# A reordered load and compute front for a two-layer decoder trunk, with zero matmuls ahead of two products

**Trace summary.** One profiled execution on the slowest core, in us unless ns is written; L12 is line 12 of the kernel. 1 busy time (PEld: TensorE's weight loads), 2 busy tenths in 40 slices (PEclk: granted clock), 3 DMA queues, 4 the chain that ended last, 5 costly groups with the idle time before them and its releaser, 6 DMA issues.

```text
span 1602.5 us, 17550 instructions
## 1 busy us (share of the span) xinstructions
PE 1499.9 (94%) x7059; PEld 1237.7 (77%) x7060; DVE 1328.7 (83%) x1206; ACT 991.7 (62%) x893; POOL 46.0 (3%) x46
## 2 busy tenths in 40 slices
PE   2897999998999789999999999999999999999995
PEld 2675778887777667888888888888888888888884
DVE  6885698776887779889888898888888888988997
ACT  2544443344474437777777777777777777777772
POOL 0000030000200003000000000000000000000000
PEclk9998999999999979999999999999999999999998
DMA  9882678884556338999999999999999999999991
GB/s 344 308 320 84 206 233 320 305 287 163 190 191 229 110 133 324 357 363 382 375 352 352 363 352 349 372 344 362 365 345 361 359 356 354 355 364 349 365 361 45
DMA packets 163163, 482.65 MB, mean 301 GB/s; under 512 B 8844, under 2 KB 10988, under 8 KB 163076
## 3 DMA queue, kind: packets, MB, share of 16 engines
q1 hardware_dynamic: 160612, 477.23, 81.5%
q10 hardware_dynamic: 2464, 4.23, 0.8%
HBM read 480.38 MB, written 1.05 MB: 300 GB/s over the span
## 4 chain that ended last, share of the span: by engine, by line
PE 55%; DVE 6%; issue 1%; ACT 1%; DVEq 0%; ACTq 0%
PE bank L1044 17%; PE bank L1046 17%; PE bank L1045 17%; DVE w_lo L1654 4%; PE bank L1117 1%; ACT w_hi L622 1%; PE bank L1441 1%; PE bank L1447 0%; DVE tok L2233 0%; PE bank L1448 0%; DVE hf_lo L1922 0%; DVE stat L1765 0%; DVE y_t L1758 0%; DVE y_t L1745 0%; DVE arena L2171 0%
## 5 line engine op out<-in xcount | busy, mean ns | idle before, releaser
L1654 DVE TENSOR_TENSOR w_lo<-raw,w_hi 128x2048 fp32r<-128x2048 f32 x405 | 929.9, 2324 | 109.9 <-ACT w_hi L622 87.3
L622 ACT ACTIVATE w_hi<-raw 128x2048 fp32r<-128x2048 f32 x336 | 639.6, 1918 | 164.8 <-PE bank L1046 164.8
L1044 PE MATMUL bank<-w_hi,l_hi 128*128 128x512 f32 (+1 forms) x1376 | 547.4, 398 | 31.4 <-DVE l_lo L1711 12.0
L1046 PE MATMUL bank<-w_hi,l_lo 128*128 128x512 f32 (+1 forms) x1376 | 538.2, 391 | 0.0
L1045 PE MATMUL bank<-w_lo,l_hi 128*128 128x512 f32 (+1 forms) x1376 | 537.6, 391 | 0.0
L1044 PEld LDWEIGHTS bank<-w_hi,l_hi 128*128 128x128 f32 x1376 | 261.7, 190 | 88.4 <-issue 26.9
L1046 PEld LDWEIGHTS bank<-w_hi,l_lo 128*128 128x128 f32 x1376 | 261.5, 190 | 55.4
L1045 PEld LDWEIGHTS bank<-w_lo,l_hi 128*128 128x128 f32 x1376 | 262.1, 191 | 51.5 <-issue 0.2
L1044 PE MATMUL bank<-w_hi,hf_hi 128*128 128x512 f32 x528 | 207.9, 394 | 3.7 <-DVE hf_lo L1922 3.0
L1046 PE MATMUL bank<-w_hi,hf_lo 128*128 128x512 f32 x528 | 205.9, 390 | 0.0
L1045 PE MATMUL bank<-w_lo,hf_hi 128*128 128x512 f32 x528 | 205.6, 389 | 0.0
(11 more groups left out here) (256 smaller groups left out, 799.4 us busy)
## 6 DMA issues: line engine op xcount, KB each, us to landing
raw<-in_moe_w_gate SPq DMA_DIRECT2D x112, 1024.0 KB, 7.4
raw<-in_moe_w_up SPq DMA_DIRECT2D x112, 1024.0 KB, 7.2
raw<-in_moe_w_down SPq DMA_DIRECT2D x112, 1024.0 KB, 7.3
raw<-in_ada_w SPq DMA_DIRECT2D x48, 1024.0 KB, 6.6
raw<-in_rec_w_in SPq DMA_DIRECT2D x16, 1024.0 KB, 5.5
raw<-in_attn_w_in SPq DMA_DIRECT2D x12, 1024.0 KB, 7.7
raw<-in_ffn_w_gate SPq DMA_DIRECT2D x11, 1024.0 KB, 5.2
raw<-in_ffn_w_up SPq DMA_DIRECT2D x11, 1024.0 KB, 5.6
```

What stands on the lines that cost most here:

```text
L622: act.activation(w_hi[:, m % SPLITS, :], raw[:, raw_i % SLOTS, :], ACT.Copy).then_inc(hi_ready, 1)
L1044: pe.matmul(dst, hi, w_hi_k, start=start, stop=False)
L1046: return pe.matmul(dst, lo, w_hi_k, start=False, stop=stop)
L1654: dve.tensor_tensor(w_lo[:, m % SPLITS, 0:n], raw[:, raw_i % SLOTS, 0:n], w_hi[:, m % SPLITS, 0:n].bitcast(F32), ALU.subtract).then_inc(ra ...
```

**Timings so far.**

| | before |
|---|---|
| median of 3 runs | 1606.08 us (1597.51 to 1607.53) |
| profiled execution: its time, its span | 1604.49 us, 1602.5 us |
| TensorE busy (weight loads beside it) | 1499.9 us, 94% (1237.7 us, 77%) |
| VectorE busy | 1328.7 us, 83% |
| ScalarE busy | 991.7 us, 62% |
| bytes moved | 482.65 MB, mean 301 GB/s |
| mean granted TensorE clock | 0.979 of full speed |
| TensorE's waits in the first 130 us | for VectorE's acc (the ada sums) 13.5 us, for x 7.6 us, for VectorE's w_lo 6.7 us |
| TensorE's waits at 530 to 600 us | for VectorE's l_lo twice: 5.6 us (L1711), 3.7 us (L2215) |

**Computes.**

```python
mods = jnp.einsum('bd,ldm->lbm', jax.nn.silu(c), ada_w) + ada_b[:, None, :]   # c (1,1024), ada_w (2,1024,6144)
for i in range(DEPTH):                                  # DEPTH = 2, x is (1, 256, 1024) f32
    shift_m, scale_m, gate_m, shift_f, scale_f, gate_f = jnp.split(mods[i][:, None, :], 6, axis=-1)
    j = i // 2
    u = x * (1.0 + scale_m) + shift_m
    if i % N_MIXERS == 0:
        y = moba_mixer(u, positions, attn_w_in[j], attn_w_out[j])       # q, k, v = u @ w_in; rotary; attention; w_out
    else:
        y = hgrn2_mixer(u, rec_w_in[j], rec_lb_logits, i, rec_norm_w[j], rec_w_out[j])
    x = layer_norm(ALPHA * x + (1.0 + gate_m) * y, ln_g[i, 0], ln_b[i, 0])
    u = x * (1.0 + scale_f) + shift_f
    if i % 2 == 0:
        y = swiglu(u, ffn_w_gate[j], ffn_w_up[j], ffn_w_down[j])        # d_ff 2816
    else:
        y = moe_swiglu(u, router_w[j], moe_w_gate[j], moe_w_up[j], moe_w_down[j])   # top 2 of 8, d_ff 3584
    x = layer_norm(ALPHA * x + (1.0 + gate_f) * y, ln_g[i, 1], ln_b[i, 1])
```

**Modification.** The first 36 parts have a new order (FRONT): the units ada 0 and ada 2, that is the first halves of shift and scale, come ahead, and then the first halves of the contraction of the three first weight units, between them ada 1 and 3, and their second halves after those. x comes as two tiles. The first three projections are made half by half, into the banks of Y_B and two pair banks, so that the first halves need only the first half of the left operand. The later ada parts are interleaved with the projections; unit 9 is read behind the attention, with the fold that uses it. `warm_up` multiplies by a column of zeros: six matmuls into a bank that the next product overwrites, ahead of the first weight product, and eight ahead of the second half of the first expert's gather. In the recurrence the low parts of the second output projection's weights are made behind the gated heads instead of ahead of them, those of the last recurrence unit and two more at head 3, and GpSimd's second whole_x waits for other semaphores. Left out below: semaphore declarations, bookkeeping of counts, ScalarE's side of the new order behind the modulation, and PAIR_AT.

```diff
@@ -91,7 +89,17 @@
-RAW = [(u, h) for u in plan_stream() for h in range(parts_of(u))]
+FRONT = [(("ada", 0), 0), (("ada", 0), 1), (("ada", 2), 0), (("ada", 2), 1),
+         (("qkv", 0), 0), (("ada", 1), 0), (("qkv", 1), 0), (("ada", 1), 1),
+         (("qkv", 2), 0), (("ada", 3), 0), (("ada", 3), 1), (("qkv", 0), 1), (("qkv", 1), 1), (("qkv", 2), 1),
+         (("ada", 4), 0), (("qkv", 3), 0), (("ada", 4), 1), (("qkv", 3), 1),
+         (("ada", 5), 0), (("qkv", 4), 0), (("ada", 5), 1), (("qkv", 4), 1),
+         (("ada", 6), 0), (("qkv", 5), 0), (("ada", 6), 1), (("qkv", 5), 1),
+         (("ada", 7), 0), (("ada", 7), 1), (("wo", 0), 0), (("ada", 8), 0), (("ada", 8), 1),
+         (("wo", 0), 1), (("wo", 1), 0), (("wo", 1), 1), (("ada", 9), 0), (("ada", 9), 1)]
+X_BEHIND = {(("ada", 2), 1): 0, (("qkv", 0), 0): 1}
+ADA_ORDER = [0, 2, 1, 3] + list(range(4, DEPTH * ADA_UNITS))
+RAW = FRONT + [(u, h) for u in plan_stream() for h in range(parts_of(u))]
@@ -510,8 +527,9 @@
                 src, n = raw_source(unit, h)
                 dst = raw[:, i % SLOTS, 0:n].rearrange("p (k n) -> p k n", k=src.shape[1])
                 sp.dma_start(dst, src).then_inc(raw_filled[i % SLOTS], 16)
-                if i == 1:
-                    sp.dma_start(x_t[:], x[0].rearrange("(t p) d -> p t d", p=P)).then_inc(x_loaded, 16)
+                if (unit, h) in X_BEHIND:
+                    t = X_BEHIND[unit, h]
+                    sp.dma_start(x_t[:, t, :], x[0, t * P:(t + 1) * P, :]).then_inc(x_loaded[t], 16)
             def expert_weights(p):
@@ -593,7 +611,7 @@
                     pool.tensor_tensor(out[:, t, :], out[:, t, :], rows[1], ALU.add).then_inc(x_whole, 1)
             whole_x(0, x_t, early_rows, [(gate_full, NT)] * NT)
-            whole_x(1, x_t, early_rows, [(zturn_full, zturn(2, NT - 1, 1))] * NT)
+            whole_x(1, x_t, early_rows, [(l_lo_ready, 12), (recturn_read, 7)])
             pool.wait_ge(gcum_ready, 1)
@@ -699,37 +717,59 @@
                 act.activation(stat[:, t, 14:15], stat[:, t, 13:14], ACT.Sqrt).then_inc(std_ready, 1)
-            splits.ahead(("qkv", 0), 0)
+            def modulate_x(t, half):
+                if half == 0:
+                    b, read = pair_take(), pair_free
+                else:
+                    act.wait_ge(xturn_full, t + 1)
+                    b, read = TURN_B, xturn_read
+                ks, ts = slice(4 * half, 4 * half + 4), slice(t * P, (t + 1) * P)
+                for j in range(4):
+                    k = 4 * half + j
+                    ins = act.activation(big_a[:, k, ts], b[:, j * P:(j + 1) * P], ACT.Identity,
+                                         scale=modc[:, 0, KD + k:KD + k + 1], bias=modc[:, 0, k:k + 1])
+                ins.then_inc(read, 1)
+                act.wait_ge(read, t + 1)
+                act.activation(l_hi[:, ks, ts], big_a[:, ks, ts], ACT.Copy).then_inc(l_hi_ready, 1)
+            splits.upto(SPLIT_AT[("qkv", 0), 0])
+            act.wait_ge(ada_cols_read, 2)
+            for t in range(NT):
+                modulate_x(t, 0)
+            splits.upto(SPLIT_AT[("qkv", 1), 1])
             act.wait_ge(ada_cols_read, 4)
             for t in range(NT):
-                for half in range(2):
-                    split_left(t, half, lambda k: dict(func=ACT.Identity, scale=modc[:, 0, KD + k:KD + k + 1],
-                                                       bias=modc[:, 0, k:k + 1]))
-            splits.ahead(("qkv", 0), 2)
+                modulate_x(t, 1)
+            splits.upto(SPLIT_AT[("qkv", 2), 1])
             act.wait_ge(angles_ready, 1)
             act.activation(ang[:, 2:4], ang[:, 2:4], ACT.Sin).then_inc(sincos_ready, 1)
             act.wait_ge(lb_logits_ready, 1)
@@ -1112,6 +1153,11 @@
                                        whi[:, k, hs], wlo[:, k, hs], start=False, stop=(k == 1))
                 return ins
+            def warm_up(dst, n):
+                for _ in range(n):
+                    pe.matmul(dst[:], ident_b[:], future[:, 0:1].to_broadcast([P, W]), start=True, stop=True)
             def turn_four(dst, ins_of):
                 for j in range(4):
                     ins = pe.transpose(dst[:, j * P:(j + 1) * P], ins_of(j), ident[:])
@@ -1159,25 +1210,40 @@
             pe.transpose(SMALL_B[:, KD:3 * KD], lb_rows, ident[0:2 * KD, 0:2 * KD])
             pe.transpose(SMALL_B[:, 2 * P:2 * P + 4 * DEPTH * KD], ln_rows_in, ident[0:4 * DEPTH * KD, 0:4 * DEPTH * KD])
             pe.transpose(SMALL_B[:, 3 * KD:4 * KD], nw_rows, ident[0:KD, 0:KD]).then_inc(rows_turned, 1)
-            pe.wait_ge(x_loaded, 16)
-            turn_x([0])
             pe.wait_ge(c_ready, 1)
             pe.wait_ge(rows_read, 1)
-            for a in range(4):
-                add_partitions(a)
-            turn_x([1])
+            add_partitions(0)
+            turn_x(0)
+            add_partitions(2)
+            turn_x(1)
+            turn_rest_of_x(0)
+            warm_up(Y_B[3], 6)
             def project_qkv(u):
                 for t in range(NT):
                     product(claim(), ("qkv", u), t).then_inc(pair_full, 1)
-            for u in range(5):
-                project_qkv(u)
-                if u >= 1:
-                    add_partitions(3 + u)
+            for u in range(2):
+                for t in range(NT):
+                    half_product(Y_B[2 * u + t], ("qkv", u), t, 0)
+            add_partitions(1)
+            k_banks = []
+            for t in range(NT):
+                k_banks.append(claim())
+                half_product(k_banks[t], ("qkv", 2), t, 0)
+                if t == 0:
+                    add_partitions(3)
+            turn_rest_of_x(1)
+            for u in range(2):
+                for t in range(NT):
+                    half_product(Y_B[2 * u + t], ("qkv", u), t, 1).then_inc(qk_full, 1)
+            for t in range(NT):
+                half_product(k_banks[t], ("qkv", 2), t, 1).then_inc(pair_full, 1)
+            project_qkv(3)
+            add_partitions(4)
+            project_qkv(4)
+            add_partitions(5)
             pe.wait_ge(rotated, NT)
             def turn_heads(first_column):
@@ -1224,6 +1290,7 @@
             pe.wait_ge(head_free, NH)
             for u in range(2):
                 product(Y_B[u], ("wo", u), 0).then_inc(y_full, 1)
+                add_partitions(8 + u)
             product(Y_B[2], ("wo", 0), 1).then_inc(y_full, 1)
             half_product(Y_B[3], ("wo", 1), 1, 0)
             turn_z(1, 0)
@@ -1467,10 +1534,11 @@
                     pe.matmul(places[1], before[:], mask[1], start=False, stop=True).then_inc(places_full, 1)
                     pe.matmul(totals, ones[:], mask[0], start=True, stop=False)
                     pe.matmul(totals, ones[:], mask[1], start=False, stop=True).then_inc(totals_full, 1)
+                    pe.wait_ge(pair_free, PAIR_AT["turn_put2"])
+                    warm_up(GATE_B, 8)
                     pe.wait_ge(me["picks_ready"], 2)
                     for half in range(2):
                         first_gather(1, half).then_inc(me["pick_full"], 1)
-                    pe.wait_ge(pair_free, PAIR_AT["turn_put2"])
                 else:
                     pe.wait_ge(me["picks_ready"], 1)
@@ -1790,14 +1858,29 @@
                                              in1=late_rows[1][:, hs], op0=ALU.mult, op1=ALU.add).then_inc(z_ready, 1)
             dve.wait_ge(consts_ready, 1)
-            for a in range(4):
-                for h in range(2):
-                    ada_part(a, h)
+            def low(u, h, unit="qkv"):
+                splits.upto(SPLIT_AT[(unit, u), h])
+            ada_part(0, 0)
+            ada_part(0, 1)
+            ada_part(2, 0)
+            ada_read(0)
+            ada_part(2, 1)
+            ada_read(2)
+            low(0, 0)
+            left_low(0, 0, 1)
+            ada_part(1, 0)
+            left_low(1, 0, 2)
+            low(1, 0)
+            ada_part(1, 1)
+            low(2, 0)
+            ada_part(3, 0)
+            ada_read(1)
+            ada_part(3, 1)
+            low(0, 1)
             ada_read(3)
-            left_lows(0)
-            splits.ahead(("qkv", 0), 2)
+            low(1, 1)
+            left_low(0, 1, 3)
             dve.wait_ge(pos_loaded, 16)
@@ -1829,7 +1912,16 @@
             settled()
             step(dve.tensor_tensor(l0, l0, m, ALU.subtract))
             dve.tensor_tensor(l1, l1, m, ALU.subtract).then_inc(lb_logits_ready, 1)
-            splits.ahead(("qkv", 1), 2)
+            left_low(1, 1, 4)
+            low(2, 1)
+            ada_part(4, 0)
+            low(3, 0)
+            ada_part(4, 1)
+            low(3, 1)
+            ada_part(5, 0)
+            low(4, 0)
+            ada_part(5, 1)
+            low(4, 1)
             dve.wait_ge(lb_exp_ready, 1)
             step(dve.tensor_tensor(total, e0, e1, ALU.add))
             settled()
@@ -1845,11 +1937,10 @@
             step(dve.tensor_tensor(lb, both, e0, ALU.subtract))
             settled()
```

(91 more changed lines are left out.)

**After the run.** The kernel now needs 1.6% less time.

| | before | after |
|---|---|---|
| median | 1604.42 us (1597.51 to 1607.53, 4 runs) | 1575.47 us (1573.31 to 1579.77, 4 runs) |
| ratio of after to before, 95% interval | | 0.9835 (0.9802 to 0.9867) |
| span of the profiled execution | 1602.5 us | 1574.3 us |
| mean granted TensorE clock | 0.979 | 0.986 |

The account below looks back on a forecast made before the run. The prediction took VectorE to pace the kernel up to the rotation, with the earlier start kept through the TensorE-bound experts. Its terms, -18 + 2 - 3 + 1 = -18 us, took 1606 to 1588 us, range 1578 to 1599.

Parts of the forecast that it names:

- The first product starts near 26 us: Front: VectorE's eight ada parts set the pace before; with four needed, the first weight product starts near 26 us, 23 earlier.
- the forecast's count of VectorE's steps: Front: fourth ada part ends near 21 us, ScalarE's modulation and copy take 2.1 us, one low half 2.3 us.
- VectorE paces the projections until the rotation: Projections: VectorE, not TensorE, paces them; 68 us of its work puts the rotation near 77 us instead of 101.81.
- 18 us at the attention, less 2 us behind it for the ada parts moved there: Attention starts 18 us earlier; two ada parts (6 us) moved behind it, where VectorE has gaps, cost 2 us.
- The repairs give 3 us: Second output projection: repairs act on TensorE's 5.6 us wait for a left low and gain 3 us.
- The eight zero matmuls ahead of the first expert's gather cost 1 us net, the six ahead of the first product are free: Eight cost 2 to 3 us ahead of the gather, faster products return 1.9 at most, net +1; six fall in a wait.

**Why the prediction was right in direction and too small.**

**The main cause.** The kernel became 29 us faster (1604.42 to 1575.47 us), and most of it comes from the front: the first weight product starts 22 us earlier (26.41 instead of 48.49 us), which is worth about 18 to 20 us, 19.6 by the traces. Two repairs give the rest. GpSimd no longer runs beside VectorE at the start of the recurrence: 4.6 us. And VectorE no longer makes three weight lows (the low parts of weight parts) ahead of the left low (the low part of the left operand) of the second output projection: 4.4 us. Each repair was undone by itself, and both were run alone. The front was not run alone: its share is what the repairs leave, and with half of its earlier start undone the kernel took 10.5 us more. TensorE is busy for 849.64 of 850 us in the experts after as before, so what is won ahead of them is kept.

**"The first product starts near 26 us": right, and for a partly wrong reason.** It started at 26.41 us instead of 48.49. The forecast held that VectorE's eight ada sums set the pace before. They did not: with three quarters of them left out of the kernel before, the first product still started at 48.45 us and the time was 1601.9 against 1603.26 us (ratio 1.0003). ScalarE works in program order, and its next work was the copy of the first weight part, ninth in the stream, which landed at 32.6 us; it then copied the second part too and modulated four pieces of x, and VectorE made the first weight low last, behind all four left lows. The sums were read at 36.3 us, 0.8 us ahead of the modulation, so they were close to holding it but did not.

The new order gains in two equal steps. With all eight ada parts put ahead again in the new front, the first product started at 37.5 us. So 11 us of the 22 come from what stands between the landing and the product: one weight copy and one piece of the left operand instead of two copies and four pieces, and the weight low made ahead of the left low instead of behind it (2.3 us). These parts are read from the traces; they were not undone one by one. The other 11 us come from the four 1 MB parts that no longer stand ahead of the first weight part in the stream; in the kernel before with three quarters of the sums left out VectorE's waits show them landing 2.7 us apart. The weight part lands 12.0 us earlier, as the second tile of x now comes behind it too, and about 1 us of that is lost again (0.3 us in ScalarE's wait for the sums, 0.8 to the six zero matmuls). With all eight parts ahead, too, leaving out three quarters of the sums did not move the first product (37.6 us). In the changed kernel itself the two lie close together: the weight part is copied from 20.59 us on and the sums are read at 22.64, so there the forecast's count of VectorE's steps gave the right time.

**"VectorE paces the projections until the rotation": wrong, though its time was met.** The rotation was forecast for 77 us and began at 77.65. That is luck: in the new front VectorE happens to have almost no gaps (59.12 of 62.90 us busy), so that adding up its work gives the time. But from the first product to the turn of q (the transposes of q ahead of the attention) TensorE was busy for 59.51 of 59.60 us before and 61.49 of 62.90 after. And with the ada parts put ahead again, with VectorE's work up to the rotation unchanged, the rotation began at 88.30 us, the turn of q came 10.6 us later and the whole took 1585.95 us. So the projections are paced by TensorE, from whatever start it is given.

**"18 us at the attention, less 2 us behind it for the ada parts moved there": close, and 2 us too many.** The attention's scores began 19.5 us earlier and the transposes behind the dense layer 19.6 us earlier, of which some may be the clock of the two executions. The sums moved behind the attention cost one wait of 0.6 us.

**"The repairs give 3 us": the term that was mis-sized most.** Alone the two repairs brought the kernel before from 1602.16 to 1593.32 us, 8.8 us (ratio 0.9946, 0.9927 to 0.9965). The forecast counted a part of TensorE's 5.6 us wait for the left low of the second output projection; all but 0.5 us of it went, 4.4 us by the traces, and with VectorE's old order there put back alone the kernel took 1580.79 us. And the forecast had no term at all for GpSimd's moved semaphore, though the page of the kernel before lists 12.0 us of TensorE's waits for left lows, and by its waits they lie in four places. GpSimd's multiply and add of the first tile of x ran beside VectorE, whose three multiply-adds took 4.47 instead of 2.33 us and whose subtraction for the left low 2.83 instead of 0.69; TensorE waited 2.8 us and 4.6 us were lost by the recurrence's first chunk product. With GpSimd's wait alone put back the kernel took 1581.66 us and both durations were back. The Trainium skill states this in "SBUF — State Buffer", section "Who interferes with whom": a VectorE instruction with two SBUF inputs contends with a GpSimd instruction that reads SBUF, and which of the two is blocked goes by the order in which they are issued. The trace agrees: both slow instructions have two inputs in SBUF, both start behind one of GpSimd's (410.7 us behind 410.61, 413.48 behind 413.08), and each ends about 0.55 us behind the end of that one (413.55 and 413.00, 416.31 and 415.75).

**"The eight zero matmuls ahead of the first expert's gather cost 1 us net, the six ahead of the first product are free": close to nothing, as far as it can be measured.** Without all fourteen the kernel took 1577.9 us, ratio 0.9851 (0.9827 to 0.9876) against 0.9835 (0.9802 to 0.9867) with them, and the spans were 1574.6 and 1574.3 us. The gather is not the longest way to the expert's left operand: VectorE's picks (fourteen instructions that make the gather's selection, 3.7 us) and the small steps behind them are. So the eight, 1.9 us long, only made TensorE's wait 1.2 us shorter, and the expert's first product started within 0.3 us of the same time. What they do to the clock there stays small: six to seven matmuls of that product at about 0.63 us with them, seven to eight without. The six in front were not quite free where they stand, as the first product starts at 25.60 us without them and at 26.41 with them, but by the turn of q the kernel with them is 1.0 us ahead.

The corrected sum, from the starts on TensorE: -19.6 - 4.6 - 4.4 - 0.7 + 1.0 = -28.3 us, against 28.2 in the spans. The -0.7 fell in the router's stage, and the +1.0 behind the start of the first expert, where TensorE waits 2.3 us for weight lows instead of 1.2. The forecast of 1588 us with the two repairs at their measured 9 us instead of 3 is 1582; the rest is the front (2 us), the 2 us that the moved sums did not cost, the 1 us for the zero matmuls, and a before that measured 1.6 us lower.

**What to carry to other kernels.**

Before an engine is named as the one that sets a start, follow every operand of that start back to its load, and read what each engine has ahead of it in program order: here the weight's place in the stream and one copy too many in ScalarE's list held the product, while VectorE, the busiest engine up to there, did not. When a change moves a wait of GpSimd, look for VectorE's instructions beside it that take longer than their equals elsewhere. And price small repairs from the waits of the engine that is the bottleneck, each by itself, as two of them gave a third of this gain.

**What the runs showed of the hardware that was not expected.**

Beside a GpSimd tensor_tensor of 2.4 to 2.8 us a VectorE instruction with two inputs in SBUF took 2.1 us more, in two forms: a subtraction of 0.69 us took 2.83, and a multiply-add of 0.75 us took 2.89. GpSimd's own instructions took 2.67 and 2.82 us there instead of 2.40. Eight zero matmuls (1.90 us) just ahead of a gather and a 2.4 us wait did not keep the clock up: the product behind started with matmuls of 0.63 us, as it did without them, and the granted clock was below full speed at 550 to 570 us in both (0.74 with them, 0.82 without). In the front the six did shorten the slow stretch, from thirteen matmuls of 0.63 us or more to two, and yet the attention's scores began only 0.3 us earlier.
